# Weight transfers of a core's own products moved up in the queue, halo scales picked from a table, query roots ahead of the last splits

**Trace summary.** The page is one execution under the profiler, slowest core; times in us unless marked ns, Lnnn a source line. Parts: engine busy times, 40 slices in busy tenths (PEclk is TensorE's granted clock), DMA queues, the critical chain, the costliest instruction groups (busy, mean ns, idle before and its releaser), DMA issues. The chain is left out here.

```text
span 690.6 us, 9229 instructions; the slowest of 8 cores (680.3 to 690.6 us)
## 1 busy us (share of the span) xinstructions
PE 627.9 (91%) x3697; PEld 526.9 (76%) x3697; DVE 321.2 (47%) x534; ACT 254.3 (37%) x400; POOL 216.1 (31%) x191
## 2 busy tenths in 40 slices
PE   8898999999999969278997689997989999999997
PEld 5796998998998969266765445454888989899996
DVE  4363642543463544432624765716757253434322
ACT  4561352443242533403143123255363343434320
POOL 0653462354145243380210000000125435252531
PEclk9999999999999989767679689999999999999999
DMA  7944404331624379006000000002827555546311
GB/s 206 284 132 144 125 30 153 115 104 73 237 89 147 101 206 238 13 21 240 4 1 0 1 1 0 0 1 67 291 109 264 186 183 183 189 176 200 111 56 62
DMA packets 28412, 81.94 MB, mean 119 GB/s; under 512 B 3730, under 2 KB 10898, under 8 KB 26322
## 3 DMA queue, kind: packets, MB, share of 16 engines
q1 hardware_dynamic: 28370, 81.35, 37.2%
HBM read 78.20 MB, written 3.15 MB: 118 GB/s over the span
## 5 line engine op out<-in xcount | busy, mean ns | idle before, releaser
L2166 POOL TENSOR_TENSOR out_down_lo<-lasting_down_raw,out_down_hi 128x2048 fp32r<-128x2048 f32 x17 | 79.0, 4649 | 246.9 <-ACT out_down_hi L2216 246.9
L2342 PE MATMUL out_up<-out_x2T_hi,out_up_hi 128*128 128x256 f32 x256 | 72.4, 283 | 1.9 <-DVE out_x2T_lo L2285 1.9
L2342 PE MATMUL out_up<-out_x2T_hi,out_up_lo 128*128 128x256 f32 x256 | 72.4, 283 | 0.0
L2342 PE MATMUL out_up<-out_x2T_lo,out_up_hi 128*128 128x256 f32 x256 | 72.4, 283 | 0.0
L912 PE MATMUL proj_ks<-proj_w_head_hi,proj_xT_hi 128*128 128x256 f32 x192 | 56.0, 292 | 8.4 <-issue 5.2
L713 DVE SCALAR_TENSOR_TENSOR proj_xT_lo<-proj_x_raw,proj_gain,proj_xT_hi 128x256 fp32r<-128x256 f32 x80 | 48.2, 670 | 26.2 <-ACT proj_xT_hi L570 26.2
L912 PE MATMUL proj_ks<-proj_w_head_lo,proj_xT_hi 128*128 128x256 f32 x192 | 55.7, 290 | 0.0
L912 PE MATMUL proj_ks<-proj_w_head_hi,proj_xT_lo 128*128 128x256 f32 x192 | 55.6, 289 | 0.0
L2216 ACT CAST out_down_hi<-lasting_down_raw 128x2048 fp32r<-128x2048 f32 x20 | 38.1, 1906 | 44.5 <-PE out_acc L2324 38.2
L912 PE MATMUL proj_ret<-kept_w_tail_hi,proj_xT_hi 128*128 128x512 f32 x128 | 51.5, 402 | 0.0
L2342 PEld LDWEIGHTS out_up<-out_x2T_hi,out_up_hi 128*128 128x128 f32 x256 | 49.1, 192 | 2.6 <-issue 2.1
(11 more groups left out here) (386 smaller groups left out, 1549.8 us busy)
## 6 DMA issues: line engine op xcount, KB each, us to landing
lasting_up_raw<-in_w_up_blocks SPq DMA_DIRECT2D x16, 1024.0 KB, 5.1
lasting_down_raw<-in_w_down SPq DMA_DIRECT2D x16, 1024.0 KB, 4.9
proj_x_raw<-in_x_chunks SPq DMA_DIRECT2D x20, 512.0 KB, 7.0
proj_x_nat<-in_x_rows SPq DMA_DIRECT2D x20, 512.0 KB, 4.6
proj_w_raw<-in_w_blocks SPq DMA_DIRECT2D x12, 512.0 KB, 7.7
proj_w_late<-in_w_blocks SPq DMA_DIRECT2D x8, 512.0 KB, 11.3
lasting_down_raw<-in_w_out SPq DMA_DIRECT2D x4, 1024.0 KB, 6.3
kept_w_early<-in_w_blocks SPq DMA_DIRECT2D x4, 512.0 KB, 12.7
```

The lines of the kernel that those rows point to most:

```text
L2166: return sub(dn_lo[:, d % 2, :, :], dn_raw[:, d % 2, :, :], dn_hi[:, d % 2, :, :].bitcast(F32), ALU.subtract)
L2342: mm = nc.tensor.matmul(up_ps[n % 2][:, j * T:(j + 1) * T], w[:, n % 2, k, cols], h[:, k, :], start=k == 0 and i == 0, stop=k == KT - 1 an ...
```

**Timings so far.**

| | before |
|---|---|
| median of 3 runs | 695.11 us |
| profiled execution | 692.35 us |
| its span, slowest core | 690.6 us (cores 680.3 to 690.6) |
| TensorE busy | 627.9 us, 91% |
| VectorE busy | 321.2 us, 47% |
| ScalarE busy | 254.3 us, 37% |
| GpSimd busy | 216.1 us, 31% |
| DMA | 81.94 MB, mean 119 GB/s |

**Computes.**

```python
h = rms_norm(x, norm_mix[l])
z = jnp.einsum('bsd,de->bse', h, w_in[l])
(r_q, r_k, r_v, r_g, c_b, c_c, c_h, n_q, n_kc, n_vc, n_ks, n_vs, n_kw, n_vw, n_g) = jnp.split(z, split_points, axis=-1)
y_ret = retention(r_q, r_k, r_v, r_g)              # rotated q and k, state over chunks of 128
y_conv = short_conv(c_b, c_c, c_h, conv_w[l])      # b * conv3(c * h), causal: needs 2 tokens before the tile
y_nsa = nsa(n_q, n_kc, n_vc, n_ks, n_vs, n_kw, n_vw, n_g, ...)
# in nsa: q, k_s and k_w are rms-normed per head of 64; k_w, v_w are needed for a window of 256 tokens
x = x + jnp.einsum('bse,ed->bsd', jnp.concatenate([y_ret, y_conv, y_nsa], axis=-1), w_out[l])
h = rms_norm(x, norm_mlp[l])
x = x + jnp.einsum('bsf,fd->bsd', jnp.square(jax.nn.relu(jnp.einsum('bsd,df->bsf', h, w_up[l]))), w_down[l])
```

**Modification.** Four things are altered. The transfers of own blocks 3, 4, 5 and 7 come earlier in SyncE's order, and the attention masks and block rows one step later. The scales of the halo tiles are no longer computed from four more row loads, squares and roots, but picked out of the scales of the sixteen tiles by a table of zeros and ones (multiply and sum on VectorE). The square, sum and root of the queries come before the splits of own blocks 4 to 7 instead of among the last of them. The query scaling on VectorE comes before the last split.

```diff
+def halo_tiles(core):
+    return [max(t - HALO_TILES + n, 0) for t in own_tiles(core) for n in range(HALO_TILES)]
...
 (SyncE)
+            sp.dma_start(spare[:, at:at + PICKS * 2 * NC], a["halo_pick"][0].partition_broadcast(P))\
+                .then_inc(consts_in, 16)
             sp.dma_start(kept.which[:, :], a["which"]).then_inc(which_in, 16)
-            sp.dma_start(raw_masks, a["masks"]).then_inc(masks_in, 16)
             for n in range(NC):
                 load_x(n + 1)
-                load_rows(2 * n + 2)
-                load_rows(2 * n + 3)
+                if n < NC - 1:
+                    load_rows(2 * n + 2)
+                    load_rows(2 * n + 3)
+                if n == 1:
+                    sp.dma_start(raw_masks, a["masks"]).then_inc(masks_in, 16)
...
             load_w(NKEY + 1)
             load_x(NC + 1)
-            load_rows(2 * NC + 2)
-            load_rows(2 * NC + 3)
-
+            load_w(NKEY + 3)
+            load_w(NKEY + 4)
...
+            load_w(NKEY + 5)
             windows.load_weights(sp, a)
-            load_w(NKEY + 3)
-            load_w(NKEY + 4)
...
-            load_w(NKEY + 5)
             windows.load_kv(sp, a, kv_scratch, 0)
             load_w(NKEY + 6)
+            load_w(NKEY + 7)
             windows.load_kv(sp, a, kv_scratch, 1)
-            load_w(NKEY + 7)
 (GpSimd)
             for n in range(NC):
-                root(n + 1)
-                if n == OWN_STEP:
+                if n < OWN_STEP:
+                    root(n + 1)
+                else:
                     w_low(NKEY)
                 key_root(n, KH)
...
             w_low(NKEY + 2)
-            root(NC + 1)
             w_low(NKEY + 3)
             w_low(NKEY + 4)
+            w_low(NKEY + 5)
             key_root(NC, WH)
-            w_low(NKEY + 5)
-            w_low(NKEY + 6)
             pool.wait_ge(q_summed_up, 1)
             link(nc.gpsimd.tensor_scalar(q_mean[:, :], q_ssq[:, :], 1.0 / HEAD, EPS, ALU.mult, ALU.add))
             nc.gpsimd.tensor_tensor(q_rstd[:, :], q_mean[:, :], neg_half[:, :], ALU.pow).then_inc(q_powered, 1)
+            w_low(NKEY + 6)
             w_low(NKEY + 7)
             pool.wait_ge(tables_in, 16 * (2 * OWN_TILES + 2))
             pool.wait_ge(own_read["act"], 3)
             pool.wait_ge(rotated, PREFIX_TILES)
+            pool.wait_ge(k_turned, NC + 1)
 (ScalarE)
-            square(2 * NC + 2)
-            square(2 * NC + 3)
             take_own(taken[0])
             w_high(NKEY + 3)
             take_own(taken[1])
+            act.wait_ge(own_read["act"], 2)
+            nc.scalar.activation(q_sq..., kept.z_own[:, :, Z_NQ:Z_NQ + NSA_HEADS * HEAD], ACT.Square)
             w_high(NKEY + 4)
             w_high(NKEY + 5)
             act.wait_ge(k_normed, NC + 1)
+            act.wait_ge(q_summed_up, 1)
             nc.scalar.copy(kw_pack[:, :, HEAD:].bitcast(F32R), kw_normed).then_inc(k_high, 1)
             take_own(taken[2])
+            act.wait_ge(tables_in, 16 * (2 * OWN_TILES + 2))
+            nc.scalar.mul(kept.q_gains[:, :], kept.q_gains[:, :], HEAD ** -0.5).then_inc(q_gains_set, 1)
 (VectorE)
+            def scale_halo():
+                dve.wait_ge(rstd_done, NC)
+                link(nc.vector.tensor_tensor(halo_pick[:, :, :], halo_pick[:, :, :],
+                                             rstd[:, 0:2 * NC].unsqueeze(1).to_broadcast([P, PICKS, 2 * NC]),
+                                             ALU.mult))
+                nc.vector.tensor_reduce(rstd[:, 2 * NC:2 * NX], halo_pick[:, :, :], AX_X, ALU.add)\
+                    .then_inc(halo_scaled, 1)
...
             w_low(NKEY + 3)
+            dve.wait_ge(q_squared, 1)
+            nc.vector.tensor_reduce(q_ssq[:, :], q_sq, AX_X, ALU.add).then_inc(q_summed_up, 1)
             w_low(NKEY + 4)
...
             take_conv(convs[0])
             take_conv(convs[1])
-            dve.wait_ge(q_squared, 1)
-            nc.vector.tensor_reduce(q_ssq[:, :], q_sq, AX_X, ALU.add).then_inc(q_summed_up, 1)
-            w_low(NKEY + 7)
-            take_conv(convs[2])
...
             (query scaling, 4 operations)
+            w_low(NKEY + 7)
+            take_conv(convs[2])
+            take_conv(convs[3])
+            (swish denominator and product, 3 operations)
+            take_conv(convs[4])
+            take_conv(convs[5])
```

More of the change, by code:

```diff
@@ L205, in projection_phase @@
         KH = OWN_TILES * GROUPS
+        PICKS = 2 * HALO_TILES
+        at = BANK // 2
+        halo_pick = spare[:, at:at + PICKS * 2 * NC].rearrange("p (h t) -> p h t", h=PICKS)
         k_raw = m.sb("k_raw", [P, KH, HEAD])
@@ L262, in projection_phase @@
         scales_read = m.sem("scales_read")
+        halo_scaled = m.sem("halo_scaled")
         kv_sum = m.sem("kv_sum")
@@ L409, in _ @@
             sp.dma_start(kept.conv_flag[:, :], a["conv_flag"]).then_inc(consts_in, 16)
+            sp.dma_start(spare[:, at:at + PICKS * 2 * NC], a["halo_pick"][0].partition_broadcast(P))\
+                .then_inc(consts_in, 16)
             sp.dma_start(kept.which[:, :], a["which"]).then_inc(which_in, 16)
-            sp.dma_start(raw_masks, a["masks"]).then_inc(masks_in, 16)
             for n in range(NC):
                 load_x(n + 1)
-                load_rows(2 * n + 2)
-                load_rows(2 * n + 3)
+                if n < NC - 1:
[3 more added lines that the diff above has]
+                    sp.dma_start(raw_masks, a["masks"]).then_inc(masks_in, 16)
                 for t in range(2 * n, min(2 * n + 2, PREFIX_TILES)):
                     load_rot(t)
-                if n in (2, 3):
-                    sp.wait_ge((masks_set, rows_set)[n - 2], 1)
-                    sp.dma_start(raw_rows, a["block_rows"][:, (n - 2) * RP:(n - 1) * RP]).then_inc(rows_in, 16)
+                if n in (3, 4):
+                    sp.wait_ge((masks_set, rows_set)[n - 3], 1)
+                    sp.dma_start(raw_rows, a["block_rows"][:, (n - 3) * RP:(n - 2) * RP]).then_inc(rows_in, 16)
                 if n >= 1:
@@ L447, in _ @@
             sp.wait_ge(x_lo_done, 2 * NX)
-            sp.wait_ge(squared, 2 * NX)
+            sp.wait_ge(squared, 2 * NC)
             sp.wait_ge(state_used, PREFIX_TILES)
-            load_w(NKEY + 5)
             windows.load_kv(sp, a, kv_scratch, 0)
             load_w(NKEY + 6)
+            load_w(NKEY + 7)
             windows.load_kv(sp, a, kv_scratch, 1)
-            load_w(NKEY + 7)
             sp.wait_ge(tables_in, 16 * (2 * OWN_TILES + 2))
@@ L633, in _ @@
             square(1)
-            act.wait_ge(consts_in, 16 * 4)
+            act.wait_ge(consts_in, 16 * 5)
             nc.scalar.copy(gate_hi[:, :, :], gate_raw[:, :, :]).then_inc(gate_split, 1)
@@ L640, in _ @@
                 x_high(n + 1)
-                if n == 1:
+                if n == 2:
                     act.wait_ge(masks_in, 16)
                     nc.scalar.copy(kept.masks[:, :], raw_masks).then_inc(masks_set, 1)
-                if n in (3, 4):
-                    act.wait_ge(rows_in, 16 * (n - 2))
+                if n in (4, 5):
+                    act.wait_ge(rows_in, 16 * (n - 3))
                     for g in range(GROUPS):
-                        copy = nc.scalar.copy(kept.ka_s[BLOCK_ROWS:BLOCK_ROWS + NBLKS, g, (n - 3) * RP:(n - 2) * RP],
+                        copy = nc.scalar.copy(kept.ka_s[BLOCK_ROWS:BLOCK_ROWS + NBLKS, g, (n - 4) * RP:(n - 3) * RP],
                                               raw_rows)
@@ L651, in _ @@
                     key_high(n - 1)
-                square(2 * n + 2)
-                if n == OWN_STEP:
+                if n < OWN_STEP:
+                    square(2 * n + 2)
+                else:
                     w_high(NKEY)
@@ L657, in _ @@
                 take_ret(2 * n)
-                square(2 * n + 3)
+                if n < OWN_STEP:
+                    square(2 * n + 3)
                 if n == OWN_STEP:
@@ L674, in _ @@
             take_own(taken[1])
+            act.wait_ge(own_read["act"], 2)
+            nc.scalar.activation(q_sq.rearrange("p (t h) d -> p t (h d)", t=OWN_TILES),
+                                 kept.z_own[:, :, Z_NQ:Z_NQ + NSA_HEADS * HEAD], ACT.Square).then_inc(q_squared, 1)
             w_high(NKEY + 4)
@@ L689, in _ @@
                 nc.scalar.copy(ka[0:HEAD], view[HEAD:])
[L690 to L693, removed]
             act.wait_ge(own_read["act"], 4)
@@ L796, in take_halo_scales @@
                 dve.wait_ge(scales_read, i + 1)
+            def scale_halo():
[5 more added lines that the diff above has]
+                    .then_inc(halo_scaled, 1)
+                dve.wait_ge(halo_scaled, 1)
             def take_window(f):
@@ L801, in take_window @@
                 dve.wait_ge(own_sum, f + 1)
-                dve.wait_ge(rstd_done, n + 1)
                 for j in range(2):
@@ L829, in _ @@
             w_low(3, 1)
-            dve.wait_ge(consts_in, 16 * 4)
+            dve.wait_ge(consts_in, 16 * 5)
             dve.wait_ge(gate_split, 1)
```

(23 more changed lines are left out.)

**Forecast.** The prediction took GpSimd's late low half of the last weight block, then its rotations, to bound the phase's end, not TensorE. Terms 9.8 + 10 + 2 gave about 22 us, taken as 21: 674 us, range 665 to 685.

**After the run.** New time over old: 0.9724, so faster.

The changed kernel took 678.44 us (median of 4 runs, 673.63 upwards) against 696.02 us for the kernel before on the same chip. The ratio is 0.9724 with a 95% interval from 0.966 to 0.9787, which is 19.2 us less, uncertain by some 4 us. One of the four runs (709.91 us), and one of the four of a kernel in the experiments (735.87 us), was a slow one, with one die at a lower granted clock, and is in neither ratio; without it the median here is 677.73 us, and that is the figure used from here on. The profiled execution has a span of 675.8 us on its slowest core, which is again core 3; the eight cores end at 662.0 to 675.8 us.

The account below looks back on a forecast made before the run.

Parts of the forecast that it names:

- Query root ahead of the last splits: End of projection phase, GpSimd: with the root moved, the last low half ends 2.3 us after rounding, gaining 9.8 us.
- Transfers sooner by about 12 us: Last weight block's transfer: about 2 MB less ahead of it at 205 GB/s, 10 us, plus perhaps 2 us of idle queue.
- The idle part: Transfer queue: its idle time while the row loads waited on their squares adds perhaps 2 us of gain.
- The rotations stay 12.1 us behind the split: GpSimd, end of projection phase: the 12.1 us of rotations stays behind the last split.
- The sum of 22 us: Projection phase gain: 9.8 us for the root, 10 for the transfer and 2 for the idle queue, about 22 us.
- The check against TensorE's waits: Projection phase: about 22 us agrees with TensorE's two waits of 17.9 us and some 2 us of slow products.
- Later stages do the same work: After the projection phase: work stays the same, the slow clock may or may not move; 21 us taken.
- The way to a slower time: GpSimd and VectorE order: late block data stalls TensorE at the window-key transposes, about 700 us; chance of slower 0.02.

**Why the prediction was right, and where it was off.**

The time was forecast at 674 us and came to 678.44 us. By the ratio of 0.9724 the gain is 19.2 us, uncertain by some 4 us, where 21 were forecast. The main cause is what was forecast: GpSimd's chain ended the phase, and the low half of the last weight block came 21.6 us earlier on it (47.8 to 26.2 us after the last gate product, in the mean of the eight cores). The next phase began 20.5 us earlier (60.4 to 39.9), and the mean span of the cores fell by the same 20.5 us (687.6 to 667.1).

**Query root ahead of the last splits: right.** The forecast gave it 9.8 us. Before, the low half ended 12.1 us behind the rounding of its block, now 2.5 us: 9.6 us. With everything but this part in place the kernel took 683.6 us, the low half again came 12.1 us behind the rounding, and the next phase began 9.6 us later than with the whole change (49.5 against 39.9 us after the gate product). Alone, the new order took 11.8 us off the kernel (684.27 us): TensorE's wait for the last block fell from 11.1 to 1.6 us in the mean of the cores.

**Transfers sooner by about 12 us: about right in size, not in how it was made up.** The forecast took 10 us from 2 MB at 205 GB/s and 2 us from a queue that stood idle. The block was rounded 12.0 us sooner (35.7 to 23.7), but 1.6 us of that came with the query order alone (35.7 to 34.1), and the transfers and the halo table gave the other 10.4. Left out one at a time they cost little: with the old queue order the block was rounded 2.2 us later than in the whole change and the kernel took 677.47 us, with the halo row loads back 3.4 us later and 676.80 us, against 677.73 us. With both left out it was rounded 10.4 us later, the phase was 7.9 us longer and the kernel took 684.27 us. So counting the bytes ahead of a transfer does not price each part; why either of the two does almost the work of both was not found. The idle part was real: in the kernel before, the queue stood at a row load for 13.1 us, as SyncE's own waits from 205 to 300 us on core 3 show:

```profile
SPq L384 <- ACT proj_x_nat L586: 13.1, 1, 13.1
SPq L365 <- POOL proj_w_head_lo L464: 11.6, 2, 9.7
```

The Trainium skill, page "DMA: Bandwidth & Descriptors", section "Anatomy of one DMA — SWDGE (gpsimd) path", says that a semaphore wait happens on the issuing sequencer before dispatch, not in the DMA engines; the trace agrees, since the weight transfers behind the row load were held with it, for up to those 13.1 us. But with the halo row loads back in the changed kernel SyncE stood at one for 12.7 us again, on core 3, and that cost no more than the 3.4 us above.

**The rotations stay 12.1 us behind the split: the step that was off.** On core 3 they took 12.1 us before and 13.3 us after (269.23 to 282.49 us); in the mean of the cores the next phase began 12.6 us behind the low half before and 13.7 us after, but 11.2 us behind it with the query order alone. On core 3 the same rotation took 1.00 us before (from 297.08 us) and 2.31 us after (from 273.01 us), where VectorE was busy beside it with the query scaling and its half of the split (269.41 to 274.94 us). So the parts do not add up: the query order alone took 12.6 us off the phase and all the rest alone 10.9 us, together 20.5 us. The sum of 22 us comes to 20.5 us by 9.6 for the root, 12.0 for the rounding and 1.1 us lost in the rotations. What stretched them was not isolated by a run.

**The check against TensorE's waits: right in the sum.** The forecast set its 22 us against TensorE's two waits and its slow products. TensorE stood still for 14.8 us after the gate product before (3.7 and 11.1, the mean of the cores) and for 0.7 us after, and its last product came 18.0 us earlier (56.0 to 38.0). TensorE did not end the phase in either kernel: its last product ended 4.4 us before the next phase in the kernel before and 1.9 us before it now, in the mean of the cores, and GpSimd's last rotation 0.5 us before it on every core. The next bound is near, though: VectorE, which reads TensorE's last product, ended 1.5 us before the next phase in the mean, so a shorter chain on GpSimd would give about 1 us more, an estimate from these gaps, and then meet the work of the other two.

**Later stages do the same work: right in the mean, not for each core.** The mixing stage, from the start of the next phase to the first VectorE operation of the output stage, is 306 to 480 us on core 3 of the kernel before, and not up to about 420 us as stated with the profile before. It took 176.2 us before and 176.4 us after in the mean of eight cores. But in both kernels single cores take 173 to 180 us. Busy time over that stage, first core 3 before and after, then core 1 before and after:

```profile
core 3: us, PE busy (x) PEld busy (x) DVE busy (x) ACT busy (x) POOL busy (x), PEclk, DMA share, GB/s
306.00:480.00 174.00, 150.58 (x613) 93.70 (x613) 86.98 (x211) 57.12 (x124) 9.93 (x16) 0.84 0.09 32
```

```profile
283.00:463.00 180.00, 157.04 (x613) 99.47 (x613) 87.80 (x212) 57.80 (x124) 9.97 (x16) 0.79 0.09 32
```

```profile
297.50:476.00 178.50, 156.77 (x613) 99.08 (x613) 87.07 (x211) 57.15 (x124) 9.98 (x16) 0.79 0.10 31
```

```profile
278.30:452.00 173.70, 150.35 (x613) 93.59 (x613) 87.52 (x212) 57.69 (x124) 9.98 (x16) 0.83 0.10 33
```

The same 613 products take 150.4 to 150.6 us at a granted clock of 0.83 to 0.84 and 156.8 to 157.0 us at 0.79. Core 3 went from the better to the worse, core 1 the other way. In the profiled executions the mean end of the cores fell by 19.5 us (687.4 to 667.9), the slowest core's by 14.8 us (690.6 to 675.8). So of one profiled execution the slowest core says less than the mean of the cores. What decides which core gets which clock was not found. The stage up to the gate product was 1.4 us longer in the mean (237.4 to 238.8 us), but 237.2 us in two of the experiments, so no cost of the change is shown there.

**The way to a slower time did not come.** The forecast feared that the window-key root behind the sixth block's split, or the query scaling ahead of the last split on VectorE, would stall TensorE. The second left a trace: in the whole change six of eight cores waited 0.2 to 1.8 us for VectorE's low half of the last block. At the transposes of the window keys none waited.

**What to carry to other kernels.**

Ahead of an engine's last piece of work that the phase waits for, put nothing that could have been done earlier: here the query root ahead of a 2.4 us split cost 9.6 us of the phase, and 6 us (last of the parts) to 12 us (first of them) of the time. Find the engine that ends the phase by what ends last before the next one begins, and write the phase as its chain: block rounded, low half made, rotations done. When several parts of a change relieve one term of that chain, leave out each alone and both together before giving each a price: here two parts of the queue were worth 2.2 and 3.4 us of the rounding one at a time, and 10.4 us together. And note how far the other engines are behind, here 1.5 to 1.9 us, as the gain from the first ends there. A transfer that waits for its buffer holds all transfers behind it in program order, so look at SyncE's own waits, not only at the bytes.

**What the runs showed of the hardware.**

The spread of the mixing stage was not expected: the same 613 products on the same kernel took 6.4 us more on one core than on another, with the granted clock at 0.79 against 0.84, and the stage as a whole 5 to 6 us more. The stage took 173 to 180 us in all six kernels, on changing cores, so the end of the slowest core can hide or add several microseconds of a gain that the mean of the cores shows whole.

Operations of VectorE and GpSimd also took longer where they ran at the same time. In the kernel with the halo rows loaded again, core 5 made both halves of the last block at the same time:

```profile
L475 POOL TENSOR_TENSOR proj_w_third_lo<-proj_w_raw,proj_w_third_hi x1: 2478/2478/2478, 270.5 to 270.5; 128x1024 fp32r<-128x1024 f32 x1
L720 DVE TENSOR_TENSOR proj_w_third_lo<-proj_w_raw,proj_w_third_hi x1: 3295/3295/3295, 270.8 to 270.8; 128x1024 fp32r<-128x1024 f32 x1
```

These are the last block's tile by operation, with the shortest, median and longest time in ns and the first and last start. VectorE's half took 3.30 us and GpSimd's 2.48 us, where they took 1.21 and 2.34 us on core 3 of the kernel before, with GpSimd's half 4.2 us later. No run changed the overlap alone, so that it is the cause is an inference from such pairs.
